# Neighbourhood attention of a hybrid backbone: key, value and bias loads thirteen steps later in GpSimd's order, and the position bias added by VectorE instead of TensorE

## The chip, the cores and the metric

One Trainium2 chip, eight cores, one launch. Each core has TensorE (PE), VectorE (DVE), ScalarE (ACT), GpSimd (POOL) and SyncE (SP), an on-chip memory (SBUF) and eight PSUM banks of 128 x 512 fp32. The cores share nothing while they work. The metric is the device time in microseconds of the slowest core, as the median of the runs.

## The reference

Two layers act on context tokens ("p", 32 x 256) and on noisy latent tokens ("s", 2 x 2048 on a grid 64 wide), width 1024. Every sub-layer is `x + gate * rmsnorm(f(rmsnorm(x) * (1 + scale) + shift))`. Layer 0 mixes by a Fourier transform, layer 1 by attention; both end in a SwiGLU feed-forward. The latent tokens of layer 1 use neighbourhood attention with 16 heads of 64:

```
s_loc = einsum('brqhd,brikhd->bhrqik', qg, kb) * scale + bias      # bias: learned by relative position, NEG_INF outside the window
s_ctx = einsum('brqhd,bnhd->bhrqn', qg, ck) * scale                # 512 cached context keys, no bias
p = softmax(concatenate([s_loc, s_ctx]))
out = einsum('bhrqik,brikhd->brqhd', p_loc, vb) + einsum('bhrqn,bnhd->brqhd', p_ctx, cv)
```

## The kernel before, in words

Each core has 1024 context tokens and a patch of 512 latent tokens with a halo of 288. Everything is written out by hand: one program per engine, each a sequence in fixed order, tied to the others by semaphores. A stage is named by its tokens and its place: `p.f`, `s.f` (Fourier), `p.0`, `s.0` (feed-forward of layer 0), `p.a`, `s.a` (attention), `p.1`, `s.1` (feed-forward of layer 1).

The sample's attention (`attend_s`, four generators: L697 on TensorE, L1162 on ScalarE, L1585 on VectorE, L1759 on GpSimd) is woven into the up projection of p.1. `ffn_up("p.1", ...)` has 88 groups of eight 128x512 matmuls (L445): 22 columns fc of the hidden layer, each with a gate group and an up group for either token block. After every group each engine takes one step of its `attend_s`. Groups 1 to 16 are fc 0 to 3 (first block 0, then block 1, gate and up by turns); from group 17 on each fc has two gate groups, then two up groups. Step 1 is the corner scores; step 2 + 7 hp + u is part u of head pair hp (8 pairs, u = 0 to 6):

- TensorE, `scores` (L713): for u < 4 two matmuls against 128 cached keys, one per head (L721); for u = 4, 5, 6 first two matmuls that copy the bias table through an identity into the two score banks (L730, `ident` times `bm`), then four of local keys on top (L737). Then `weigh` (L744) of an earlier part: values (L761, L774) and denominators (L765, L779). The two score banks (ring `sc`) are one part's; the next part needs both free.
- ScalarE: one exponential per head out of a score bank (L1179), which frees it. Of the gate groups it computes a tanh (L980).
- VectorE: of each up group two products (L1360, L1365), which free the banks of gate and up group; of the attention a reciprocal (L1594) and a product (L1601) in u = 0, 1, 2 of the next pair.
- GpSimd issues the loads. `load8` (L1706) fetches the weights of one fc into a ring `w8` of four slots, in the trace `w`, once TensorE is done with the slot's last user. `pair(hp)` (L1760) fetches the cached keys and values of a head pair and its two bias tables: `ck` and `cv` have two slots each, `bm` four, so pair hp + 2 waits for pair hp.

```
                for hp in range(8):
                    for u in range(7):
                        if u == 1 and hp < 7:
                            pair(hp + 1)
                        yield
```

GpSimd runs its steps in the loop of `ffn_up` (L1718): load fc 0 to 3, take 16 steps, then for each fc one load and four steps. Its steps are only an order: it goes on as far as its waits let it. The bias `bm` is bf16, [128 keys, 3 parts, 512]; the local scores of a part cover all 512 columns of a bank in two pieces, laid out by `local_parts` (L298).

Of the kernel before, what the change touches and what calls it, by code (L numbers as in the profile page):

```python
# [11 lines left out]
ALU = mybir.AluOpType  # L12
# [36 lines left out]
class Ring:  # L49
# [25 lines left out]
    def before(self, name):  # L75
# [4 lines left out]
        return sig.of(key)  # L80


SIGS = ("mm", "sq", "hT", "qT", "kT", "sg", "sgd", "kTs", "msb", "lnv", "rstd", "evA", "evD", "prod", "tn", "xup", "bias", "dvec",
        "ca", "bbf", "fdc", "dcfix", "pT", "lnr", "rec", "oO", "stg", "xn", "xsq", "xln", "xrs", "xab", "xuv", "xu", "xsc",
        "cst", "sct", "l_c", "l_g", "l_b", "l_s", "l_f", "l_xo", "l_xh", "l_dx", "l_bmc", "out")

# [1 line left out]
def emit(nc, T, counting):  # L88
# [34 lines left out]
    with ExitStack() as st_:  # L123
        banks = [st_.enter_context(nc.psum_tensor("ps%d" % i, [128, 512], F32))[:, :] for i in range(8)]

        sig = {}
        for name in list(SIGS) + ["w8_%d" % i for i in range(4)] + ["wd_%d" % i for i in range(2)] + ["wx_%d" % i for i in range(4)] + \
# [3 lines left out]
            s = T.setdefault(name, Sig(name))  # L131
# [9 lines left out]
        MM, SQ, HT, QT, KT, SG, MSB = (sig[n] for n in ("mm", "sq", "hT", "qT", "kT", "sg", "msb"))  # L141
        LNV, RSTD, EVA, EVD, PROD, TN, XUP = (sig[n] for n in ("lnv", "rstd", "evA", "evD", "prod", "tn", "xup"))
        BIAS, DVEC, CAS, BBF, FDC, DCF = (sig[n] for n in ("bias", "dvec", "ca", "bbf", "fdc", "dcfix"))
        PT, LNR, REC, OO, STG = (sig[n] for n in ("pT", "lnr", "rec", "oO", "stg"))
        XN, XSQ, XLN, XRS, XAB, XUV, XU, XSC = (sig[n] for n in ("xn", "xsq", "xln", "xrs", "xab", "xuv", "xu", "xsc"))
        CST, SCT, SGD, KTS = sig["cst"], sig["sct"], sig["sgd"], sig["kTs"]
        L_C, L_G, L_B, L_S, L_F, L_XO, L_XH, L_DX, L_BMC, OUT = (
            sig[n] for n in ("l_c", "l_g", "l_b", "l_s", "l_f", "l_xo", "l_xh", "l_dx", "l_bmc", "out"))
        L_XP = [sig["l_xp%d" % i] for i in range(8)]
# [18 lines left out]
        ident = sb("ident", 5824, (128,))  # L168
# [21 lines left out]
        tn = ring("tn", [sb("tn%d" % i, O_TN + 2048 * i, (512,), F32) for i in range(3)])  # L190
        sg = ring("sg", [sb("sg%d" % i, O_SG + 2048 * i, (512,), F32) for i in range(2)])
# [91 lines left out]
        def landed(r, pre, name):  # L283
            return sig["%s_%d" % (pre, r.number(name))].of(name)
# [89 lines left out]
        def pe_program(pe):  # L374
# [322 lines left out]
            def attend_s():  # L697
# [15 lines left out]
                def scores(hp, u):  # L713
                    x = ("s", hp, u)
                    b = [open_in(sc, x + (0,)), open_in(sc, x + (1,))]
                    if u == 0:
                        pe.wait_ge(*landed(ck, "ck", hp))
                    if u < 4:
                        for h in range(2):
                            po = h * 64  # L720
                            m = pe.matmul(b[h], lhsT=ck.tile(hp)[po:po + 64, u * 128:(u + 1) * 128], rhs=qT_s[po:po + 64, hp],  # L721
                                          start=True, stop=True)
                        m.then_inc(*MM.up(("sc",) + x))
                        if u == 3:
                            ck.ended(hp, MM, ("sc",) + x)
                        return
                    for h in range(2):
                        if u == 4:
                            pe.wait_ge(*landed(bm, "bm", (hp, h)))
                        pe.matmul(b[h], lhsT=ident, rhs=bm.tile((hp, h))[:, u - 4], start=True, stop=False, skip_group_check=True)  # L730
                    for kt, ko, c0, q0, q1 in local_parts(u):
                        for h in range(2):
                            po = h * 64
                            q = qT_s[po:po + 64, hp]
                            q = halo_cols(q) if q0 < 0 else q[:, q0:q1]
                            n = 128 if q0 < 0 else q1 - q0
                            m = pe.matmul(b[h][:, c0:c0 + n], lhsT=kT_s[kt][po:po + 64, hp, ko:ko + 128], rhs=q,  # L737
                                          start=False, stop=True, skip_group_check=True)
                    m.then_inc(*MM.up(("sc",) + x))
                    if u == 6:  # L740
                        for h in range(2):
                            bm.ended((hp, h), MM, ("sc",) + x)

                def weigh(hp, u):  # L744
                    x = ("s", hp, u)
# [143 lines left out]
        def act_program(act):  # L889
# [272 lines left out]
            def attend_s():  # L1162
                act.wait_ge(*XUP.of(("p.a", 1, 7)))
                for h in range(2):
                    act.wait_ge(*MM.of(("cor", h)))
                    act.activation(out=pt_c[0:32, h], in_=sc.tile(("cor", h))[0:32, 0:256].rearrange("p (a b) -> p a b", a=8),
                                   func=AF.Exp).then_inc(*PT.up(("cor", h)))
                    sc.ended(("cor", h), PT, ("cor", h))
# [3 lines that stand above are left out]
                        x = ("s", hp, u)  # L1172
                        t = pt_s.take(x)
                        ev = pt_s.before(x)
                        if ev:
                            act.wait_ge(*ev)
                        act.wait_ge(*MM.of(("sc",) + x))
                        for h in range(2):
                            act.activation(out=t[:, h], in_=sc.tile(x + (h,)), func=AF.Exp).then_inc(*PT.up(x + (h,)))  # L1179
                            sc.ended(x + (h,), PT, x + (h,))  # L1180
                        yield
                for _ in range(3):
                    yield
# [69 lines left out]
        def dve_program(dve):  # L1253
# [331 lines left out]
            def attend_s():  # L1585
                yield

                def recip(hp, half):
                    n = ("s", hp, half)
                    if half == 0:  # L1590
                        rec_s.take(("s", hp))
                        dve.wait_ge(*MM.of(("pv", "s", hp, 6)))
                    h = slice(256 * half, 256 * half + 256)
                    dve.reciprocal(out=rec_s.tile(("s", hp))[:, h], in_=st.tile(("s", hp))[:, h]).then_inc(*REC.up(n))  # L1594

                def finish(hp):
                    for half in range(2):
                        n = ("s", hp, half)
                        h = slice(256 * half, 256 * half + 256)
                        dve.wait_ge(*REC.of(n))  # L1600
                        dve.tensor_tensor(out=qT_s[:, hp, h], in0=ot.tile(("s", hp))[:, h], in1=rec_s.tile(("s", hp))[:, h],  # L1601
                                          op=ALU.mult).then_inc(*OO.up(n))
                    ot.ended(("s", hp), OO, ("s", hp, 1))
                    st.ended(("s", hp), OO, ("s", hp, 1))

                for hp in range(8):
                    for u in range(7):
                        if hp > 0 and u in (0, 1):
                            recip(hp - 1, u)
                        if hp > 0 and u == 2:  # L1610
                            finish(hp - 1)
                        yield
                for u in range(2):
                    recip(7, u)
                    yield
                finish(7)
                yield
# [87 lines left out]
        def pool_program(pool):  # L1705
# [53 lines left out]
            def attend_s():  # L1759
# [21 lines left out]
                pool.wait_ge(*MM.of(("v", "s.a", 3, 6)))  # L1781
                pair(0)
                yield
                pool.wait_ge(*XUP.of(("p.a", 1, 7)))
                for hp in range(8):
                    for u in range(7):
                        if u == 1 and hp < 7:
# [329 lines left out]
```

## Time and profile before

| | us |
|---|---|
| three runs | 1400.18, 1397.40, 1400.77 |
| median | 1400.18 |
| the profiled execution | 1398.63 |
| its span on the slowest core (core 2) | 1397.1 |
| spans of the eight cores | 1386.0 to 1397.1 |
| TensorE busy, core 2 | 1259.0 |
| ScalarE busy, core 2 | 585.0 |
| VectorE busy, core 2 | 505.1 |
| mean granted clock of TensorE, core 2 | 0.974 |

The profile is of one execution, on its slowest core, and its span runs from the first to the last instruction. Busy times are shares of that span; for TensorE they are modelled from pipelined matmuls, so that neighbours overlap: eight 128x512 matmuls listed with 1.90 us follow each other so that the next work starts after 1.73 to 1.83 us. "Idle" time in brackets is the time before an instruction in which its engine had nothing, with what ended it. The granted clock is the share of full speed (2.4 GHz) that TensorE was given; half of it is 1.2 GHz.

### The profile page before, as it was taken

How to read it: one execution, taken by the hardware profiler on the slowest of the kernel's cores; microseconds unless marked ns; L12 is line 12 of the kernel's file. 1: busy time of each engine (PE TensorE's matmuls, PEld its weight loads, DVE VectorE, ACT ScalarE, POOL GpSimd, SP SyncE). 2: the span in 40 equal slices, each digit the busy share in tenths (PEclk: the TensorE clock that was granted, in tenths of full speed). 3: DMA queues.
4: the chain of work that ended last, by engine and by line, in shares of the span. 5: the costliest groups of instructions: out<-in, count | busy, mean ns of one | idle time of the engine just before them, and what ended most of it. 6: DMA issues, size and time to landing. Idle time of an engine off the chain costs nothing.

```text
span 1397.1 us, 21998 instructions; the slowest of 8 cores (1386.0 to 1397.1 us)
## 1 busy us (share of the span) xinstructions
PE 1259.0 (90%) x7450; PEld 615.4 (44%) x7450; DVE 505.1 (36%) x904; ACT 585.0 (42%) x1078; POOL 129.3 (9%) x249
## 2 busy tenths in 40 slices
PE   1289899999999989999879999989899999999895
PEld 0144345444444445555434544644334444444342
DVE  0378771732200183210454330924244433017103
ACT  1577466631112363112467645744344214342121
POOL 1000100011100001101000000111111010101000
PEclk9999879999999999999999999999999999999997
DMA  9956953458865647855735543565365344939961
GB/s 176 242 138 153 151 141 61 75 98 146 150 109 93 102 77 125 142 86 93 138 77 116 132 86 58 101 99 87 65 118 91 57 76 78 164 62 175 212 109 60
DMA packets 48970, 157.85 MB, mean 113 GB/s; under 512 B 5953, under 2 KB 12129, under 8 KB 48610
## 3 DMA queue, kind: packets, MB, share of 16 engines
q0 software_dynamic: 34752, 124.17, 52.6%
q1 hardware_dynamic: 14114, 32.28, 6.9%
q8 instruction: 66, 1.08, 0.3%
q14 instruction: 38, 0.31, 0.1%
HBM read 265.91 MB, written 14.68 MB: 201 GB/s over the span
## 4 chain that ended last, share of the span: by engine, by line
PE 74%; DMA 9%; issue 6%; DVE 5%; ACT 5%; SPq 1%; DVEq 0%; POOL 0%; ACTq 0%; POOLq 0%
PE ps L445 32%; PE ps L484 17%; PE ps L509 5%; PE ps L622 5%; DMA w<-guW 4%; DMA Xp<-xT_p 3%; DVE tn L1307 2%; PE ps L639 2%; PE ps L403 1%; PE ps L567 1%; PE ps L532 1%; PE ps L392 1%; PE ps L413 1%; PE ps L672 1%; PE ps L593 1%
## 5 line engine op out<-in xcount | busy, mean ns | idle before, releaser
L445 PE MATMUL ps<-hT_p,w 128*128 128x512 bf16 x1408 | 323.4, 383 | 8.1 <-DMA w<-guW 7.6
L445 PEld LDWEIGHTS ps<-hT_p,w 128*128 128x128 bf16 x1408 | 132.6, 98 | 172.7 <-issue 26.1
L445 PE MATMUL ps<-hT_s,w 128*128 128x512 bf16 (+1 forms) x880 | 168.7, 348 | 11.9 <-DMA w<-guW 9.0
L961 ACT ACTIVATE sq<-ps 128x512 bf16<-128x512 f32 x112 | 64.0, 571 | 250.3 <-PE ps L484 202.2
L484 PE MATMUL ps<-act_p,wd 128*128 128x512 bf16 x704 | 157.2, 379 | 0.0
L982 ACT ACTIVATE sg<-ps 128x512 f32<-128x512 f32 (+1 forms) x110 | 61.3, 559 | 224.6 <-PE ps L445 224.4
L445 PEld LDWEIGHTS ps<-hT_s,w 128*128 128x128 bf16 x880 | 86.6, 99 | 88.7 <-issue 20.6
L484 PEld LDWEIGHTS ps<-act_p,wd 128*128 128x128 bf16 x704 | 68.6, 98 | 82.1
L1369 DVE TENSOR_TENSOR act_s<-sg,ps 128x512 bf16<-128x512 f32 (+1 forms) x66 | 40.1, 608 | 134.4 <-PE ps L445 129.7
L1179 ACT ACTIVATE pT_s<-ps 128x512 bf16<-128x512 f32 x112 | 60.7, 595 | 56.1 <-PE ps L737 30.5
L484 PE MATMUL ps<-act_s,wd 128*128 128x512 bf16 (+1 forms) x440 | 81.2, 342 | 2.1 <-DMA wd<-dW 2.0
L1307 DVE TENSOR_TENSOR tn<-msb_s,rst 128x512 f32<-128x512 f32 (+1 forms) x48 | 29.1, 607 | 136.5 <-ACT rst L906 136.3
L1369 DVE TENSOR_TENSOR act_p<-sg,ps 128x512 bf16<-128x512 f32 x44 | 30.2, 687 | 123.6 <-PE ps L445 94.7
L1710 POOL DMA_DIRECT2D w<-guW x66 | 35.1, 535 | 347.1 <-PE ps L445 160.7
L980 ACT ACTIVATE sg<-ps 128x512 f32<-128x512 f32 x44 | 26.3, 597 | 87.6 <-PE ps L445 87.6
L622 PE MATMUL ps<-hT_p,w 128*128 128x512 bf16 x256 | 61.5, 390 | 0.0
L413 PE MATMUL ps<-hT_p,ones 128*128 128x512 bf16 x64 | 29.2, 465 | 35.4 <-ACT hT_p L1013 23.6
L484 PEld LDWEIGHTS ps<-act_s,wd 128*128 128x128 bf16 x440 | 42.9, 98 | 38.0 <-issue 2.8
L1307 DVE TENSOR_TENSOR tn<-msb_p,rst 128x512 f32<-128x512 f32 x64 | 43.7, 683 | 38.8 <-ACT rst L906 38.2
L1365 DVE SCALAR_TENSOR_TENSOR act_p<-sg,ps 128x512 bf16<-128x512 f32 x44 | 30.3, 688 | 72.5 <-PE ps L445 70.6
L1266 DVE TENSOR_TENSOR modT<-ps,adaB 128x2 f32<-128x2 f32 x96 | 10.6, 153 | 119.0 <-PE ps L392 94.9
L1311 DVE SCALAR_TENSOR_TENSOR Xp<-tn,dv,Xp 128x512 f32<-128x512 f32 x64 | 48.1, 751 | 6.7
(161 smaller groups left out, 1660.3 us busy)
## 6 DMA issues: line engine op xcount, KB each, us to landing
w<-guW POOLq DMA_DIRECT2D x77, 512.0 KB, 6.6
w<-adaW POOLq DMA_DIRECT2D x48, 512.0 KB, 8.7
wd<-dW POOLq DMA_DIRECT2D x28, 704.0 KB, 7.4
stage<-xtok_s SPq DMA_DIRECT2D x16, 512.0 KB, 22.0
w<-qkW POOLq DMA_DIRECT2D x16, 512.0 KB, 5.5
bm<-BM POOLq DMA_DIRECT2D x16, 384.0 KB, 6.4
wx<-guW POOLq DMA_DIRECT2D x11, 512.0 KB, 13.8
Xp<-xT_p SPq DMA_DIRECT2D x8, 512.0 KB, 29.6
```

The lines of the kernel that those rows point to most:

```text
L413: m = pe.matmul(b[:, 0:w], lhsT=ones, rhs=hT_t[stg_[0], blk][:, c], start=c == 0, stop=c == 7)
L445: m = pe.matmul(b[:, 0:w], lhsT=wt[:, half, dc], rhs=hT_t[g, blk][:, dc], start=dc == 0, stop=dc == 7)
L484: m = pe.matmul(b[:, 0:w], lhsT=wt[:, fc], rhs=act_t[stg_][:, fc, cols(g, blk)], start=fc == 0, stop=fc == NFC - 1)
L509: m = pe.matmul(b[:, 0:w], lhsT=wt[:, a, ic], rhs=src(ic, blk), start=ic == 0, stop=ic == 7)
L622: m = pe.matmul(b[:, 0:w], lhsT=wt[:, a, ic], rhs=hT_t[g, blk][:, ic], start=ic == 0, stop=ic == 7)
L961: act.activation(out=t, in_=psum.tile(n)[:, 0:w], func=AF.Square).then_inc(*SQ.up(x))
L982: act.activation(out=t, in_=psum.tile(n)[:, 0:w], func=AF.Silu).then_inc(*SG.up(n))
L1179: act.activation(out=t[:, h], in_=sc.tile(x + (h,)), func=AF.Exp).then_inc(*PT.up(x + (h,)))
L1307: dve.tensor_tensor(out=t, in0=msb_t[g, blk][:, c], in1=rst.tile(x)[:, 0:w], op=ALU.mult).then_inc(*TN.up(n))
L1311: dve.scalar_tensor_tensor(out=X(g, c, blk), in0=t, scalar=gtg[:, c:c + 1], in1=X(g, c, blk), op0=ALU.mult, op1=ALU.add).then_inc(*XUP.up( ...
L1369: dve.tensor_tensor(out=a, in0=t, in1=psum.tile(n)[:, 0:w], op=ALU.mult).then_inc(*PROD.up((stg_, fc, blk)))
L1710: pool.dma_start(out=w8.tile(name), in_=src.rearrange("p (a b c) -> p a b c", a=2, b=8)).then_inc(*sig["w8_%d" % w8.number(name)].up(name, ...
```

## The change

It has two parts. In GpSimd's program a wait on `XUP` goes and thirteen empty steps stand in front of the loop that calls `pair`. And the bias leaves TensorE: L730 is dropped, the local scores overwrite their bank, and in VectorE's `attend_s` two additions per part add `bm` to the score banks in place, with a new semaphore `bsum`, on which ScalarE's exponentials of u = 4, 5, 6 wait. The `bm` tiles are now freed by VectorE.

```
@@ pe_program, attend_s, scores
-                    for h in range(2):
-                        if u == 4:
-                            pe.wait_ge(*landed(bm, "bm", (hp, h)))
-                        pe.matmul(b[h], lhsT=ident, rhs=bm.tile((hp, h))[:, u - 4], start=True, stop=False, skip_group_check=True)
                     for kt, ko, c0, q0, q1 in local_parts(u):
...
                             m = pe.matmul(b[h][:, c0:c0 + n], lhsT=kT_s[kt][po:po + 64, hp, ko:ko + 128], rhs=q,
-                                          start=False, stop=True, skip_group_check=True)
+                                          start=True, stop=True)
                     m.then_inc(*MM.up(("sc",) + x))
-                    if u == 6:
-                        for h in range(2):
-                            bm.ended((hp, h), MM, ("sc",) + x)
@@ act_program, attend_s
                         for h in range(2):
+                            if u >= 4:
+                                act.wait_ge(*BSUM.of(x + (h,)))
                             act.activation(out=t[:, h], in_=sc.tile(x + (h,)), func=AF.Exp).then_inc(*PT.up(x + (h,)))
@@ dve_program, attend_s
                         if hp > 0 and u == 2:
                             finish(hp - 1)
+                        if u >= 4:
+                            x = ("s", hp, u)
+                            for h in range(2):
+                                if u == 4:
+                                    dve.wait_ge(*landed(bm, "bm", (hp, h)))
+                                if h == 0:
+                                    dve.wait_ge(*MM.of(("sc",) + x))
+                                b = sc.tile(x + (h,))
+                                dve.tensor_tensor(out=b, in0=b, in1=bm.tile((hp, h))[:, u - 4], op=ALU.add).then_inc(
+                                    *BSUM.up(x + (h,)))
+                                if u == 6:
+                                    bm.ended((hp, h), BSUM, x + (h,))
                         yield
@@ pool_program, attend_s
                 pair(0)
                 yield
-                pool.wait_ge(*XUP.of(("p.a", 1, 7)))
+
+                for _ in range(13):
+                    yield
                 for hp in range(8):
```

What the thirteen steps do to GpSimd's order. Before, from the loads of pair 2 on (`ck_150` to `bm_147`; pair 3 is `ck_151` to `bm_149`; `w_0_75` and the others are the four weight slots, here of fc 4, 5):

```order
L1765 DMA ck_150<-ckT 128x512
L1770 DMA cv_152<-cv 128x512
L1778 DMA bm_146<-BM 128x1536
L1778 DMA bm_147<-BM 128x1536
L1710 DMA w_0_75<-guW 128x2048
L1765 DMA ck_151<-ckT 128x512
L1770 DMA cv_153<-cv 128x512
L1778 DMA bm_148<-BM 128x1536
L1778 DMA bm_149<-BM 128x1536
L1710 DMA w_1_76<-guW 128x2048
```

Now, the same place, which follows pair 1 directly as before:

```order
L1717 DMA w_0_75<-guW 128x2048
L1717 DMA w_1_76<-guW 128x2048
L1772 DMA ck_150<-ckT 128x512
L1777 DMA cv_152<-cv 128x512
L1785 DMA bm_146<-BM 128x1536
L1785 DMA bm_147<-BM 128x1536
L1717 DMA w_2_77<-guW 128x2048
L1717 DMA w_3_78<-guW 128x2048
L1772 DMA ck_151<-ckT 128x512
L1777 DMA cv_153<-cv 128x512
```

The weights of fc 4 and 5 stood behind pairs 2 and 3 and stand in front of pair 2; those of fc 6 and 7 stand in front of pair 3. Further on pair 4 stands behind fc 9, pair 5 behind fc 10, pair 6 behind fc 12, pair 7 behind fc 14; before they stood behind fc 5, 7, 9 and 11.

TensorE, step u = 4 of head pair 1 between two groups of fc 2 weights, before:

```order
L445 MATMUL ps<-hT_p_68,w_2_77 128x512 x8
L730 MATMUL ps<-bm_148,ident 128x512
L730 MATMUL ps<-bm_149,ident 128x512
L737 MATMUL ps<-qT_s,kT_s_143 128x256 x4
L761 MATMUL ps<-pT_s_158,cv_153 64x512 x2
L765 MATMUL ps<-pT_s_158,ones 64x512 x2
L445 MATMUL ps<-hT_p_68,w_2_77 128x512 x8
```

and now:

```order
L445 MATMUL ps<-hT_p_68,w_2_77 128x512 x8
L733 MATMUL ps<-qT_s,kT_s_143 128x256 x4
L754 MATMUL ps<-pT_s_158,cv_153 64x512 x2
L758 MATMUL ps<-pT_s_158,ones 64x512 x2
L445 MATMUL ps<-hT_p_68,w_2_77 128x512 x8
```

The two identity matmuls are gone and the rest stands as it did. VectorE, steps u = 4, 5, 6 of head pair 0, now (before, these rows are the same without those of L1615):

```order
L1355 SCALAR_TENSOR_TENSOR sg_94<-sg_94,ps 128x512
L1360 SCALAR_TENSOR_TENSOR act_p_73<-sg_94,ps 128x512
L1615 TENSOR_TENSOR ps<-ps,bm_146 128x512
L1615 TENSOR_TENSOR ps<-ps,bm_147 128x512
L1615 TENSOR_TENSOR ps<-ps,bm_146 128x512
L1615 TENSOR_TENSOR ps<-ps,bm_147 128x512
L1355 SCALAR_TENSOR_TENSOR sg_95<-sg_95,ps 128x512
L1360 SCALAR_TENSOR_TENSOR act_p_73<-sg_95,ps 128x512
L1615 TENSOR_TENSOR ps<-ps,bm_146 128x512
L1615 TENSOR_TENSOR ps<-ps,bm_147 128x512
L1589 RECIPROCAL rec_s_161<-ps 128x256
```

L1355 and L1360 here are L1360 and L1365 of the kernel before. In a step that follows an up group the two additions stand behind both products; in one that follows a gate group they stand alone.

## Rows read from the trace of the kernel before

**Rows 1.** The page: the span, and busy time by engine.
```profile
span 1397.1 us, 21998 instructions; the slowest of 8 cores (1386.0 to 1397.1 us)
...
PE 1259.0 (90%) x7450; PEld 615.4 (44%) x7450; DVE 505.1 (36%) x904; ACT 585.0 (42%) x1078; POOL 129.3 (9%) x249
```

**Rows 2.** Chain that ended last, in order of time: start us, us, what.
```profile
915.78 7.55 DMA ck<-ckT
...
985.01 9.80 DMA w<-guW
...
1013.73 7.71 DMA w<-guW
```

**Rows 3.** Waits, 900 to 1120 us, cores 0 and 4: total us, times, longest.
```profile
PE ps L445 <- DMA w<-guW: 8.7, 2, 5.8
...
PE ps L445 <- DMA w<-guW: 5.7, 2, 3.8
```

**Rows 4.** Timeline of POOL: start us, us, instruction, idle time before it.
```profile
933.26 0.54 POOL L1765 DMA_DIRECT2D ck<-ckT  x1 [13.24 <-PE ps L721]
...
953.46 0.53 POOL L1765 DMA_DIRECT2D ck<-ckT  x1 [4.11 <-PE ps L721]
...
973.65 0.54 POOL L1765 DMA_DIRECT2D ck<-ckT  x1 [8.31 <-PE ps L721]
...
983.97 1.06 POOL L1778 DMA_DIRECT2D bm<-BM  x2 [5.21 <-PE ps L737]
985.01 1.08 POOL L1710 DMA_DIRECT2D w<-guW  x2
1002.40 0.54 POOL L1765 DMA_DIRECT2D ck<-ckT  x1 [16.31 <-PE ps L721]
...
1013.73 1.08 POOL L1710 DMA_DIRECT2D w<-guW  x2
1024.34 0.54 POOL L1765 DMA_DIRECT2D ck<-ckT  x1 [9.53 <-PE ps L721]
```

**Rows 5.** Timeline of PE at the first of the two weight waits.
```profile
994.95 3.57 PE L445 MATMUL ps<-hT_p,w 128*128 128x512 bf16 x8 [5.94 <-DMA w<-guW]
...
998.99 2.54 PE L445 MATMUL ps<-hT_p,w 128*128 128x512 bf16 x8
```

**Rows 6.** Windows: length, busy us (instructions) by engine, granted clock, DMA share, GB/s.
```profile
984.00:1003.20 19.20, 13.26 (x65) 4.70 (x65) 6.64 (x8) 5.98 (x12) 2.62 (x5) 0.82 0.53 96
...
1025.10:1098.00 72.90, 72.89 (x463) 29.91 (x462) 26.98 (x36) 33.20 (x62) 7.96 (x15) 1.00 0.50 88
```

**Rows 7.** Timeline of PE: steps u = 5, u = 6, then u = 0.
```profile
937.21 1.90 PE L445 MATMUL ps<-hT_p,w 128*128 128x512 bf16 x8
...
939.47 0.39 PE L737 MATMUL ps<-qT_s,kT_s 64*128 64x384 bf16 x4
939.79 0.30 PE L774 MATMUL ps<-pT_s,V_s 128*64 128x256 bf16 x2
...
940.35 1.90 PE L445 MATMUL ps<-hT_p,w 128*128 128x512 bf16 x8
...
942.62 0.39 PE L737 MATMUL ps<-qT_s,kT_s 64*128 64x384 bf16 x4
...
943.50 1.90 PE L445 MATMUL ps<-hT_p,w 128*128 128x512 bf16 x8
945.33 0.39 PE L721 MATMUL ps<-qT_s,ck 64*128 64x512 bf16 x2
```

**Rows 8.** Timeline of DVE and ACT in the step u = 6 of rows 7.
```profile
942.36 0.69 DVE L1365 SCALAR_TENSOR_TENSOR act_p<-sg,ps 128x512 bf16<-128x512 f32 x1 [1.77 <-PE ps L445]
...
943.11 1.08 ACT L1179 ACTIVATE pT_s<-ps 128x512 bf16<-128x512 f32 x2 [2.06 <-PE ps L737]
```

**Rows 9.** The page, groups of instructions: busy us, mean ns of one, idle before.
```profile
L1179 ACT ACTIVATE pT_s<-ps 128x512 bf16<-128x512 f32 x112 | 60.7, 595 | 56.1 <-PE ps L737 30.5
...
L1311 DVE SCALAR_TENSOR_TENSOR Xp<-tn,dv,Xp 128x512 f32<-128x512 f32 x64 | 48.1, 751 | 6.7
```

More of the change, by code:

```diff
@@ L80, in before @@
         return sig.of(key)
-SIGS = ("mm", "sq", "hT", "qT", "kT", "sg", "sgd", "kTs", "msb", "lnv", "rstd", "evA", "evD", "prod", "tn", "xup", "bias", "dvec",
+SIGS = ("mm", "sq", "hT", "qT", "kT", "sg", "sgd", "kTs", "bsum", "msb", "lnv", "rstd", "evA", "evD", "prod", "tn", "xup", "bias", "dvec",
         "ca", "bbf", "fdc", "dcfix", "pT", "lnr", "rec", "oO", "stg", "xn", "xsq", "xln", "xrs", "xab", "xuv", "xu", "xsc",
@@ L145, in emit @@
         XN, XSQ, XLN, XRS, XAB, XUV, XU, XSC = (sig[n] for n in ("xn", "xsq", "xln", "xrs", "xab", "xuv", "xu", "xsc"))
-        CST, SCT, SGD, KTS = sig["cst"], sig["sct"], sig["sgd"], sig["kTs"]
+        CST, SCT, SGD, KTS, BSUM = sig["cst"], sig["sct"], sig["sgd"], sig["kTs"], sig["bsum"]
         L_C, L_G, L_B, L_S, L_F, L_XO, L_XH, L_DX, L_BMC, OUT = (
```

## The prediction

> **What bounds the kernel now.** I read the page first. TensorE is busy for 90% of the span of the slowest core [rows 1], so a matmul that goes away, or a stall of TensorE that goes away, is worth its own length unless something else takes the place. Next the chain that ended last, in order of time: inside the stretch where the sample's attention is woven into the up projection p.1 (915 to 1098 us) it leaves TensorE three times, each time for a DMA: once for ck at the start, and twice for w<-guW, issued at 985.01 and 1013.73 [rows 2]. The waits of the other cores say the same: the two weight waits cost between 5.7 us of idle TensorE (core 4) and 8.7 us (core 0), with two waits on each of the eight [rows 3]. The GpSimd timeline says why [rows 4]: the weight loads issued at 985.01 stand in GpSimd's order behind a pair of bm loads that waited 5.21 us for L737, the last local score of a head pair. The slots of the weights had long been free. The TensorE timeline shows the price [rows 5]: idle 5.94 us, then eight matmuls in 3.57 us where eight take 1.90 [rows 7], and the next eight in 2.54. The windows put the granted clock at 0.82 between 984 and 1003.2 and at 1.00 from 1025 on [rows 6].
>
> **Part A, the loads thirteen steps later.** Removed is one wait on XUP, which had nothing to wait for: in rows 4 no ck load names VectorE, and pair 1 still directly follows pair 0. What moves are pairs 2 to 7, four loads each (ck, cv and two bm), 24 loads in all. They now stand two to four weight loads later. Pair 2 used to be tried right after pair 1, blocking the fc 4 weights until step 8; now it follows fc 5. Pairs 3 to 7 come after a weight load that itself can only be issued once TensorE has finished the group that last used the slot, and by then the bm tiles are free too: pair 3 needs step 15 of attention and stands after a load that needs group 16; pair 4 needs step 22 and follows group 24; pair 5, 29 and 28; pair 6, 36 and 36; pair 7, 43 and 44. So weights are issued when their slot is free and have some twelve groups to land.
> What that gives: the ck loads of rows 4 beat once per head pair of seven steps. Undisturbed the beat is 953.46 - 933.26 = 20.20 us and 973.65 - 953.46 = 20.19. With the stalls it is 1002.40 - 973.65 = 28.75 and 1024.34 - 1002.40 = 21.94. The excess is 8.55 + 1.74 = **10.3 us** on this core, the slow clock included. The wait for ck at the start (7.55 us to landing) is not touched, as pair 0 stays where it is.
> Next to be late would be pair 2. It goes out after fc 5, whose slot is free after group 12, about 953.5 in the old times (the ck row at 953.46 was released by the scores of step 12). Landing as slowly as the first ck, 7.55 us, it is there at 961.0; its first score stands 20.2 us after the one of step 9 at 945.33 [rows 7], at 965.5. That leaves 4.5 us, less about 1 us for the steps that become shorter. I cost it at nothing.
>
> **Part B, bias on VectorE instead of TensorE.** Removed: 48 ident matmuls, two in each of 24 steps (u = 4, 5, 6 of eight head pairs). Before, from the start of the w group to the first local score: 939.47 - 937.21 = 2.26 us. Without the ident matmuls the local scores follow the group directly, as the cached scores do in step u = 0: 945.33 - 943.50 = 1.83 us. 0.43 us each, x24 = 10.3 us of TensorE time [rows 7].
> Added: 48 VectorE additions of 128x512, PSUM in and PSUM out, with one bf16 input. The trace has no VectorE operation that writes PSUM. Nearest are the L1365 products, 0.69 us with one input in PSUM [rows 8], and above them L1311 with 0.751 us [rows 9]; from below nothing speaks for less than 0.6. I take 0.69, which the same number of elements and the PSUM input share. 48 x 0.69 = 33 us of VectorE, hidden as work: from 1025.1 to 1098 VectorE is busy 26.98 of 72.90 us [rows 6], and 24 additions make it 43.5. But each pair of additions stands between the scores and the exponentials that free the two score banks, and TensorE needs both banks for the next step. So the length of the chain counts:
> Times from the start of a w group. The local scores start at 1.83. ScalarE's exponentials started 943.11 - 942.62 = 0.49 us after the first local score [rows 7, 8], so VectorE can start at 2.32. Two additions: 3.70. The second exponential starts about 0.1 later and takes 0.595 [rows 9]: 4.40, and TensorE can go on at 4.5. TensorE itself: the rest of the step after the first local score is (939.79 - 939.47) + (940.35 - 939.79) = 0.88, so the next group starts at 2.71 and the next scores could start at 2.71 + 1.83 = 4.54. In the steps with a gate group it just fits.
> In the steps with an up group VectorE first does the product L1365, which starts 942.36 - 940.35 = 2.01 after the group and ends at 2.70. The additions then end at 4.08, the exponential at 4.78, TensorE goes on at about 4.88: **0.34 us** of wait. Half of the 24 steps are such: 12 x 0.34 = 4.1 us. No wait in the others. B nets 10.3 - 4.1 = **6.2 us**.
> Queued behind VectorE's new waits are L1360 and L1365 of the next group; the PSUM bank of a gate group is wanted four groups later, over 10 us on, so a delay of 1.4 us reaches nobody. The bm tiles are now freed by VectorE, some 2 us later than before; by Part A GpSimd asks for them later than that, except pair 6 by about a step. SP's queue is untouched.
>
> **Sum.** 10.3 + 6.2 = 16.5 us. The profiled execution took 1398.63 us, of which 1397.1 is span: 1382.1. The median of the runs, 1400.18, is 1.55 us above the profiled one, and from it I count: **1383.7 us**. Behind the attention everything keys on TensorE's progress, so it moves forward as a whole.
> Bounds: with no waits in B at all the gain is 20.6, 1379.6. With 0.751 per addition the gate steps wait 0.08 and the up steps 0.46: 6.5 us in all, B nets 3.8, 1386.1.
>
> **Rivals.**
> (1) The chain is longer than I add up, and the banks come so late that TensorE waits 0.4 to 0.5 us in every one of the 24 steps: B nets nothing, A stays: 1400.2 - 10.3 = 1389.9 us. For it: the margin in gate steps is 0.04 us, and no row shows how long a VectorE write into PSUM takes. Against: every duration used is from a neighbouring row.
> (2) Pair 2 or a later one lands late and TensorE stalls once as it did at 989: 8.5 us lost, 1392.2. For it: in rows 4 loads issued in a bunch landed slowly (9.80 us for w). Against: the 3.5 us margin worked out above.
> (3) Slower. The short waits in the 24 steps pull the clock down in the attention stretch. A group at the lower clock takes 3.57 instead of 1.90 us [rows 5, 7]; if that befell the w group of each of the 24 steps it would cost 24 x 1.67 = 40 us against a gain of 16.5: 1423.8. It decides from 10 slow groups on. Against it: rows 6 and 7 show TensorE without a gap at 1.00, and the waits I expect are 0.3 us, where the clock fell after an idle time of 5.94.
> The Trainium skill, TensorE: Matmul & The Clock Gate, section "A second HAM failure mode: psum-queue depth-cycling", speaks for this rival: a matmul kernel that cycled through its PSUM queue had TensorE idle briefly between groups often enough for the clock to swing between its two levels. No run here shows it yet; by that rule the time would be that of rival 3.
> (4) Both (1) and (2): 1398.4, no difference. Within 0.3% (4.2 us) is about what a measurement of this kernel cannot tell from no change.
>
> **How the numbers follow.** My forecast and its bounds 0.62, rival 1 0.20, rival 2 0.10, rival 3 0.04, rival 4 0.04. The range runs from 1378 (no waits in B, less the 1.5 us by which runs differ) to 1392.5 (rivals 1 and 2); outside are rivals 3 and 4 and a tail of each bound. Faster by over 0.3%: 0.92; within: 0.04; slower: 0.04.
>
> **What would show it.** In the profile after: the two waits for w<-guW in the attention stretch gone on every core, GpSimd's bm loads waiting a step (about 3 us) at most where they waited 5.21, and the granted clock there at 1.00 after the first ck. VectorE has 48 new rows of about 0.69 us, PSUM to PSUM. TensorE's wait for ScalarE before the local or next scores: about 0.3 us in a dozen steps, near none in the others. The beat per head pair falls from 20.2 us to 20.2 - 3 x 0.43 + 1.5 x 0.34 = 19.4. I am wrong if the beat is 20 or more, if additions take over 0.8 us, or if a ck or cv load ends a wait of TensorE beyond the first.

## The result and the profile after

Four runs of the changed kernel gave 1384.92, 1387.09, 1387.87 and 1577.32 us; in the last one a whole die ran at a lower clock, and such runs are left out of every median and comparison here. The median of the other three is 1387.09. Beside runs of the kernel before (median 1398.87 us) the ratio is **0.9912 [0.9889, 0.9935]**: 12.3 us faster (9.1 to 15.5, the ends of the interval times 1398.87). Run a second time in a later set of runs, the same kernel gave 1385.11 against 1400.70, ratio 0.9890 [0.9876, 0.9904]: 15.4 us (13.4 to 17.4). The forecast was 1383.7, or 16.5 us: more than the first interval allows, and inside the second. The profiled execution took 1384.92 us, and its slowest core was core 2, as before.

The page, to be laid beside rows 1 (the span, then busy us, share and instructions by engine):

```profile
span 1383.4 us, 22021 instructions; the slowest of 8 cores (1374.0 to 1383.4 us)
...
PE 1253.3 (91%) x7402; PEld 612.1 (44%) x7402; DVE 534.1 (39%) x952; ACT 587.8 (42%) x1078; POOL 129.3 (9%) x249
```

TensorE has 48 instructions fewer, VectorE 48 more and 29.0 us more work. The view of one line's instructions shows the additions (duration in ns min/median/max, first and last start):

```profile
L1615 DVE TENSOR_TENSOR ps<-ps,bm x48: 689/691/700, 938.1 to 1079.8; 128x512 f32<-128x512 f32 x48
...
who waited for it (us, times):
  ACT pT_s L1174: 36.2, 24
```

So an addition from PSUM into PSUM takes 0.691 us, the 0.69 that was borrowed from the product in rows 8. TensorE is not among those that waited for it, because ScalarE's exponential stands between them; TensorE's waits are in the waits of core 2, 900 to 1110 us (total us, times, longest):

```profile
PE ps L721 <- DMA ck<-ckT: 3.4, 1, 3.4
POOL bm L1785 <- DVE ps L1615: 2.5, 1, 2.5
...
PE ps L754 <- ACT pT_s L1174: 1.2, 1, 1.2
```

Compare with rows 3: no line `PE ps L445 <- DMA w<-guW` is left, on this core or on any other. The wait for the first ck stays. GpSimd's wait for a bm tile is down from 5.21 us [rows 4] to one of 2.5 us. New, and not forecast, is 1.2 us at L754 (1.1 or 1.2 on every core).

GpSimd's timeline (start us, us, instruction, idle time before it), beside rows 4:

```profile
953.78 0.53 POOL L1717 DMA_DIRECT2D w<-guW  x1 [3.78 <-PE ps L721]
954.30 0.54 POOL L1772 DMA_DIRECT2D ck<-ckT  x1
...
1002.50 1.13 POOL L1785 DMA_DIRECT2D bm<-BM  x2 [2.46 <-DVE ps L1615]
```

From pair 2 on each ck now stands right behind a weight load and goes out with it, and the weights go out singly. The prediction put pair 2's ck at 953.5 in the old times; it is the row at 954.30. The DMA view of 953 to 966 us has it landed 7.1 us later, at 961.4, and TensorE wants it at 965.25: 3.9 us to spare, where 3.5 were worked out.

TensorE's timeline, beside rows 7, with the scores of u = 5, u = 6, then u = 0. The groups of 938.23 and 943.86 are gate groups, that of 941.14 an up group, as is the one of 935.52 ahead of them. The scores of a step need the banks that the additions and exponentials of the step before give back: those of 940.25 and 945.99 stand behind an up step, those of 942.97 behind a gate step.

```profile
938.23 1.90 PE L445 MATMUL ps<-hT_p,w 128*128 128x512 bf16 x8
940.25 0.40 PE L733 MATMUL ps<-qT_s,kT_s 64*128 64x384 bf16 x4
...
941.14 1.90 PE L445 MATMUL ps<-hT_p,w 128*128 128x512 bf16 x8
942.97 0.39 PE L733 MATMUL ps<-qT_s,kT_s 64*128 64x384 bf16 x4
...
943.86 1.90 PE L445 MATMUL ps<-hT_p,w 128*128 128x512 bf16 x8
945.99 0.39 PE L721 MATMUL ps<-qT_s,ck 64*128 64x512 bf16 x2 [0.23 <-ACT pT_s L1174]
...
965.25 0.39 PE L721 MATMUL ps<-qT_s,ck 64*128 64x512 bf16 x2
...
984.38 0.39 PE L721 MATMUL ps<-qT_s,ck 64*128 64x512 bf16 x2
...
1003.50 0.39 PE L721 MATMUL ps<-qT_s,ck 64*128 64x512 bf16 x2
```

A group is followed by its scores after 1.83 us where nothing waits. That holds behind the gate step (942.97 - 941.14 = 1.83), where there was a margin of 0.04 us only. Behind the up steps it is 2.02 and 2.13: waits of 0.19 and 0.30, where 0.34 were forecast. In this core's whole attention, read the same way, 14 scores are late by 2.3 us together, against a forecast of 12 x 0.34 = 4.1. Ten are late by 0.18 to 0.30: nine of the twelve behind up steps, and one behind a gate step. The other four are late by 0.03 or 0.04. The three up steps that cost next to nothing each come right after another up step. The last three rows are part u = 0 of three head pairs: the beat is 19.13 and 19.12 us, forecast 19.4, before 20.20. (The other undisturbed beats are 19.26, 19.19 and 19.13; it is 20.47 where the 1.2 us at L754 fall.)

Where the wait comes from is seen in VectorE's and ScalarE's timelines, first in the up step that begins at 935.52, then in the gate step of 938.23:

```profile
937.52 0.69 DVE L1360 SCALAR_TENSOR_TENSOR act_p<-sg,ps 128x512 bf16<-128x512 f32 x1 [2.20 <-PE ps L445]
938.13 1.29 DVE L1615 TENSOR_TENSOR ps<-ps,bm 128x512 f32<-128x512 f32 x2
940.76 1.30 DVE L1615 TENSOR_TENSOR ps<-ps,bm 128x512 f32<-128x512 f32 x2 [1.34 <-PE ps L733]
```

```profile
938.91 1.20 ACT L1174 ACTIVATE pT_s<-ps 128x512 bf16<-128x512 f32 x2 [3.40 <-DVE ps L1615]
...
941.55 1.19 ACT L1174 ACTIVATE pT_s<-ps 128x512 bf16<-128x512 f32 x2 [0.73 <-DVE ps L1615]
```

The order is the forecast one: product, two additions, two exponentials. But the first addition starts at 938.13, while the product, started at 937.52, lasts until 938.21, and two additions of 0.69 are listed with 1.29 or 1.30 together. Consecutive VectorE instructions overlap by some 0.08 us each, which a sum of durations leaves out.

The TensorE rows behind the wait for the first ck, and the windows (length, busy us (instructions) of PE, PEld, DVE, ACT, POOL, then granted clock, DMA share, GB/s), for most of the attention and for the 5.1 us around that wait's end:

```profile
925.02 3.60 PE L445 MATMUL ps<-hT_p,w 128*128 128x512 bf16 x8
...
929.09 2.60 PE L445 MATMUL ps<-hT_p,w 128*128 128x512 bf16 x8
```

```profile
932.00:1082.00 150.00, 147.34 (x940) 59.54 (x938) 91.73 (x129) 76.28 (x136) 20.16 (x38) 1.00 0.56 96
924.00:929.10 5.10, 4.62 (x13) 1.30 (x14) 0.00 (x0) 1.47 (x3) 0.00 (x0) 0.50 1.08 158
```

Around the first weight wait the clock was 0.82 [rows 6]; now it is 1.00 from 932 on, short waits and all. On this core it is at 0.50, the level of 1.2 GHz, only behind the 3.42 us of idle time at the first ck, where the next group takes 3.60 us and the one after it 2.60.

For a sum over all cores I cut each core's timeline at three instructions: the first corner score (L705), the last L509 and the last L484. The middle piece, **the stretch**, holds all that the change touches. Means over the eight cores:

| | start | stretch (lowest to highest core) | L509 to L484 | after it | span |
|---|---|---|---|---|---|
| before | 914.8 | 245.9 (241.1 to 249.8) | 214.3 | 17.8 | 1392.8 |
| after | 914.8 | 230.2 (228.8 to 231.7) | 215.8 | 18.1 | 1378.8 |

On core 2 the stretch went from 248.6 to 231.2: 17.4 us, against a forecast of 16.5 made from that core's rows. The mean core gained 15.7.

### The profile page after: what moved, and what is told of

The parts are those of the page before. It is cut to its first block, busy times and chain, and to the rows that moved or that the text cites. A ratio compares the mean times of both kernels' runs of the same rounds, so it can differ in the third digit from the quotient of the medians.

```text
span 1383.4 us, 22021 instructions; the slowest of 8 cores (1374.0 to 1383.4 us)
## 1 busy us (share of the span) xinstructions
PE 1253.3 (91%) x7402; PEld 612.1 (44%) x7402; DVE 534.1 (39%) x952; ACT 587.8 (42%) x1078; POOL 129.3 (9%) x249
## 4 chain that ended last, share of the span: by engine, by line
PE 75%; DMA 8%; issue 6%; ACT 5%; DVE 5%; SPq 1%; DVEq 0%; ACTq 0%; POOL 0%; POOLq 0%
PE ps L445 33%; PE ps L484 18%; PE ps L509 5%; PE ps L622 5%; DMA Xp<-xT_p 3%; DMA w<-guW 3%; DVE tn L1302 2%; PE ps L639 2%; PE ps L403 1%; PE ps L567 1%; PE ps L413 1%; PE ps L392 1%; PE ps L721 1%; PE ps L672 1%; PE ps L593 1%
## 5 line engine op out<-in xcount | busy, mean ns | idle before, releaser
L445 PE MATMUL ps<-hT_p,w 128*128 128x512 bf16 x1408 | 321.5, 381 | 0.5 <-DVE sg L1355 0.5
L445 PEld LDWEIGHTS ps<-hT_p,w 128*128 128x128 bf16 x1408 | 132.1, 98 | 163.8 <-issue 16.4
L445 PE MATMUL ps<-hT_s,w 128*128 128x512 bf16 (+1 forms) x880 | 172.7, 354 | 10.0 <-DMA w<-guW 7.8
L484 PE MATMUL ps<-act_p,wd 128*128 128x512 bf16 x704 | 157.2, 379 | 0.0
L445 PEld LDWEIGHTS ps<-hT_s,w 128*128 128x128 bf16 x880 | 87.5, 100 | 89.8 <-issue 23.1
L484 PEld LDWEIGHTS ps<-act_p,wd 128*128 128x128 bf16 x704 | 68.6, 98 | 82.1
L484 PE MATMUL ps<-act_s,wd 128*128 128x512 bf16 (+1 forms) x440 | 81.2, 342 | 2.5 <-DMA wd<-dW 2.5
L484 PEld LDWEIGHTS ps<-act_s,wd 128*128 128x128 bf16 x440 | 43.0, 98 | 38.2 <-issue 2.9
L1360 DVE SCALAR_TENSOR_TENSOR act_p<-sg,ps 128x512 bf16<-128x512 f32 x44 | 30.3, 688 | 42.7 <-PE ps L445 41.4
```

The costliest lines, as they stand in the source:

```text
L445: m = pe.matmul(b[:, 0:w], lhsT=wt[:, half, dc], rhs=hT_t[g, blk][:, dc], start=dc == 0, stop=dc == 7)
L484: m = pe.matmul(b[:, 0:w], lhsT=wt[:, fc], rhs=act_t[stg_][:, fc, cols(g, blk)], start=fc == 0, stop=fc == NFC - 1)
```

## The experiments

Ratios are against runs of the kernel before on the same chip; "stretch" is the mean over the cores of one profiled execution.

### The two parts alone

The loads thirteen steps later in the kernel before (loads_only):

```
-                pool.wait_ge(*XUP.of(("p.a", 1, 7)))
+                for _ in range(13):
+                    yield
```

> Only the first half of the change: the thirteen steps in GpSimd's order, the bias still by ident matmuls on TensorE. Theory (the two halves add up, and this one takes away the two waits for weights): the waits for w<-guW in the attention stretch vanish on all cores, the beat per head pair stays at 20.2 us everywhere, and the kernel is 7 to 10 us faster than before (about 1390). Rival (the gain of the whole change came from the shorter steps, the loads were hidden anyway): within 3 us of before, and a weight wait elsewhere in the stretch.

Measured: 0.9937 [0.9918, 0.9956], 8.8 us; stretch 237.7, 8.2 shorter. The waits for w<-guW are gone on all cores; the wait for the first ck is there on all (1.7 to 3.9 us). New on all is a wait of 1.1 us at L761, which is L754 of the changed kernel.

The bias on VectorE with the old order of loads (bias_only; the same two lines the other way round, in the changed kernel):

> Only the second half: VectorE adds the bias, GpSimd's order as before. Theory: the undisturbed beat falls from 20.20 to about 19.15 us, 8.4 us over eight head pairs, but the bm tiles come free about 1.5 us later (VectorE frees them) and the weights behind them are wanted sooner, so each of the two weight waits grows by 1.5 to 2.5 us: 4 to 6 us faster than before (about 1394), and a third weight wait may appear. Rival (the halves simply add): 8 us faster (about 1391), with the two waits no longer than before.

Measured: 0.9964 [0.9950, 0.9977], 5.0 us; stretch 239.4, 6.5 shorter. The waits of core 2, where the stall got longer and a third one came:

```profile
POOL bm L1785 <- DVE ps L1615: 32.5, 6, 5.6
...
PE ps L445 <- DMA w<-guW: 10.1, 3, 5.8
```

Before it was 7.6 us in two waits on this core. It is the only core with a third one. In the mean of the cores the weight waits grew from 6.8 to 8.4 us in all, some 0.8 each, where 1.5 to 2.5 each was expected; on core 0 they shrank, from 8.7 to 8.0. bm is now freed by VectorE, later in the step than by TensorE, and in the old order the weights stand behind that. So the second part alone loses a little that the first gives back: 8.2 + 6.5 = 14.7 against 15.7 together. Each part is a gain by itself, and the split of the sum is shown.

### Which step sets the chain

In adds_first VectorE takes its attention step, and so the additions, between the two products of an up group instead of behind them:

```
                             psum.ended(ng, SGD, n)
+                            step()
                             dve.wait_ge(*SGD.of(n))
...
-                    step()
+                    if half == 0 or stg_ != "p.1":
+                        step()
```

> The changed kernel, with VectorE's step taken between its two products of an up group, so that the additions no longer stand behind the second product. Theory (the 0.2 to 0.3 us by which the next scores start late after an up group come from the second product ahead of the additions): these scores start 1.83 us after their group as in the other steps, the beat falls from 19.15 to about 18.8 us, the stretch is 2 to 3 us shorter than in the changed kernel. Rival (the chain additions, exponentials itself is too long, the product plays no part): beat unchanged at 19.1. Second rival: the product now late holds a PSUM bank or a buffer of the gate, TensorE or ScalarE waits for it, and the beat grows.

Measured: 0.9863 [0.9841, 0.9884]; stretch 226.6, 3.6 less than after. VectorE, then TensorE, on core 4:

```profile
936.32 1.30 DVE L1617 TENSOR_TENSOR ps<-ps,bm 128x512 f32<-128x512 f32 x2 [2.53 <-PE ps L733]
937.52 0.68 DVE L1361 SCALAR_TENSOR_TENSOR act_p<-sg,ps 128x512 bf16<-128x512 f32 x1
```

```profile
936.69 1.90 PE L445 MATMUL ps<-hT_p,w 128*128 128x512 bf16 x7
938.52 0.39 PE L733 MATMUL ps<-qT_s,kT_s 64*128 64x384 bf16 x4
...
939.41 1.90 PE L445 MATMUL ps<-hT_p,w 128*128 128x512 bf16 x8
941.24 0.39 PE L733 MATMUL ps<-qT_s,kT_s 64*128 64x384 bf16 x4
```

Now the scores follow their group after 1.83 us; on core 2 seven are late by 0.03 to 0.10 and none by more. The product in front of the additions was the cause of the waits behind the up steps. The 1.2 us at L754 went as well, which nobody had forecast: the step that moved also holds the reciprocals and the product of the attention. So did a wait of 0.45 for L1355 at the end of the attention. These two and the 2.3 us of late scores come to 3.9 us on core 2, a little over the 3.6 measured.

### What a longer chain costs, and whether the clock falls

In add_twice each pair of additions is made a second time, behind a semaphore of its own, so that the bias counts double in the scores:

```
                                 dve.tensor_tensor(out=b, in0=b, in1=bm.tile((hp, h))[:, u - 4], op=ALU.add).then_inc(
+                                    *BSUM0.up(x + (h,)))
+                            for h in range(2):
+                                b = sc.tile(x + (h,))
+                                dve.wait_ge(*BSUM0.of(x + (h,)))
+                                dve.tensor_tensor(out=b, in0=b, in1=bm.tile((hp, h))[:, u - 4], op=ALU.add).then_inc(
                                     *BSUM.up(x + (h,)))
```

> The changed kernel with every addition made twice, so that the bias is counted double and the chain from the scores to the free banks is 1.3 us longer in each of the 24 steps. Theory (TensorE waits for that chain alone, and with no more than 0.3 us of slack in it): each of the 24 steps waits about 1.2 us more, the beat grows from 19.15 to about 22.8 us, the stretch by 27 to 31 us, and the granted clock stays at 1.00 since the waits are short. Rival (short repeated waits pull the clock down): the granted clock in the stretch falls clearly below 1, groups of 3.6 us appear after the waits, and the stretch grows by more than 45 us. Second rival (there is slack for it): under 20 us.

Measured: 1.0083 [1.0067, 1.0099]; stretch 256.6, 26.4 longer, just under the 27 to 31 expected. The waits and a window of core 2:

```profile
PE ps L733 <- ACT pT_s L1174: 18.5, 16, 1.4
PE ps L721 <- ACT pT_s L1174: 8.2, 7, 1.2
```

```profile
932.00:1125.00 193.00, 161.16 (x993) 66.96 (x1009) 130.43 (x190) 77.41 (x140) 21.16 (x40) 1.00 0.47 81
```

Two things follow. The chain is what TensorE waits for: 26.7 us in 23 waits of 1.0 to 1.4 us on this core, whose stretch grew by 26.4. (The two are not quite the same sum: the 2.3 us by which scores are late in the changed kernel are in the 26.7, and 1.0 us more at L767 is not.) And VectorE is still not the bound by its work: 130 of 193 us. Rival 3 falls: with waits about four times as long as the 0.30 us of the changed kernel, behind 23 of the 24 steps with additions, the granted clock stays at 1.00 and groups are listed with 1.90 us.

### The loads again: earlier and later

In ck_first the first ck is issued ahead of the weights of fc 3 (GpSimd takes its first attention step there; `pair` is cut into `keys`, the ck load, and `rest`):

```
                 for fc in range(sk):
+                    if stg_ == "p.1" and fc == 3:
+                        step()
                     load8(("gu", stg_, fc), guW[l * NFC + fc])
...
-                pair(0)
+                keys(0)
+                yield
+                rest(0)
```

> The changed kernel, with the first ck load issued one place earlier, ahead of the weights of fc 3 (cv and bm of pair 0 behind them). Theory (the wait for ck at the start of the attention, 2.1 to 4.3 us, is the ck load queued behind 512 KB of weights, and the slow clock after it costs another 2 us): the wait falls below 1 us, the two groups after it take 1.9 us each instead of 3.6 and 2.6, the stretch is 4 to 6 us shorter than in the changed kernel. Rival (the landing of about 7 us is not the queue but the latency of a DMA after a pause): ck lands no sooner than 6 us after its issue, and less than 1 us is gained.

Measured: 0.9853 [0.9831, 0.9875]; stretch 225.2, 4.9 less than after, and between 225.0 and 225.6 on all eight cores. GpSimd and TensorE on core 7:

```profile
921.93 0.53 POOL L1774 DMA_DIRECT2D ck<-ckT  x1 [5.80 <-PE ps L639]
922.45 0.54 POOL L1717 DMA_DIRECT2D w<-guW  x1
```

```profile
924.15 1.90 PE L445 MATMUL ps<-hT_p,w 128*128 128x512 bf16 x8
926.14 0.39 PE L721 MATMUL ps<-qT_s,ck 64*128 64x512 bf16 x2
926.47 1.90 PE L445 MATMUL ps<-hT_p,w 128*128 128x512 bf16 x8
```

Ahead of the 512 KB load the same ck is there by 926.14, 4.2 us after its issue; on core 2 before it landed after 7.55 us behind it [rows 2]. Over the eight cores the first score starts 4.1 to 4.6 us after the issue of ck, where it was 5.3 to 8.1 us before. Its wait is at most 0.5 us, and the groups behind it run at 1.90 us.

In shift17_from_pair2 pairs 2 to 7 come four steps later than in the changed kernel, pair 1 where it was:

```
                         yield
+                        if hp == 0 and u == 1:
+                            for _ in range(4):
+                                yield
```

> The changed kernel with pairs 2 to 7 four steps later still, pair 1 where it is; pair 2 then goes out behind the weights of fc 6. Theory (pair 2 had 3.9 us to spare in the changed kernel: issued at 954.3, landed after 7.1, wanted at 965.25; now it is issued 6.3 us later): TensorE waits once for ck on every core, for 2 to 4 us in step 16, and the slow clock after it costs up to 2 us more; the stretch is 2 to 6 us longer than in the changed kernel. Rival (loads issued apart from a bunch land faster): ck lands in 4 us and nothing is lost.

Measured: 0.9921 [0.9904, 0.9938]; stretch 232.5, 2.3 longer. Core 3, at pair 2 and at pair 4:

```profile
966.77 0.39 PE L721 MATMUL ps<-qT_s,ck 64*128 64x512 bf16 x2 [0.92 <-DMA ck<-ckT]
...
1007.12 0.39 PE L721 MATMUL ps<-qT_s,ck 64*128 64x512 bf16 x2 [2.03 <-DMA ck<-ckT]
...
1008.26 3.38 PE L445 MATMUL ps<-hT_p,w 128*128 128x512 bf16 x8
```

Every core waits for pair 2 (0.63 to 2.44 us) and for pair 4 (0.75 to 2.17). This bears out the mechanism of rival 2 and places its edge: the changed kernel stands 3.9 us on the good side of it, four steps on the bad side. It is milder than that rival had it, 2.3 us and not 8.5: ck landed here in 5.3 to 6.6 us on cores 1 and 3 (7.5 at pair 2 of core 2; 7.1 in the changed kernel), and only three of these sixteen waits, those of 2.03, 2.17 and 2.44 us, have a slow group behind them (3.38, 3.35 and 3.17 us). The score itself is listed with 0.39 us even there; the group behind it shows the clock. Another wait, of 2.19 us, is followed by groups of 1.90. That every pair could not be moved so far is argued only, from the order of GpSimd's program: pair 1 is wanted in step 9, but would stand behind the weights of fc 4, whose slot is free after group 10.

### Both improvements, and the changed kernel again

both is adds_first and ck_first together; after_again is the changed kernel unaltered, to learn whether the 1.5 us that the piece from L509 to L484 had grown came with the change.

> The changed kernel with both amendments: the first ck load ahead of the weights of fc 3, and VectorE's additions ahead of the second product. Theory (they cure different waits, so they add): the stretch takes 225.2 - 3.6 = 221.6 us on every core, 8.5 us less than in the changed kernel, and the kernel 24 us less than before (ratio about 0.983). Rival (what the additions gain was partly the same time): stretch 224 or more.

> The changed kernel once more, unaltered, beside the others on the same chip. Its attention stretch was 15.7 us shorter than before in the mean of the cores, but its runs only 12 us (interval 9 to 15.5). Theory (what lies outside the stretch varies from run to run by 1 to 3 us and was unlucky): ratio 0.987 to 0.990, the tail from the first output projection to the last down projection 214 to 216 us as before. Rival (the change itself lengthens what follows the stretch, by 1.5 to 2 us): the tail is 215.8 us in the mean again, against 214.3 before.

Measured: both 0.9828 [0.9814, 0.9842], 1376.56 us against 1400.70; stretch 222.0, so the two add up (230.2 - 3.6 - 4.9 = 221.7). It is faster than the kernel before and, by 8.6 us, than the changed kernel in the same set of runs. One new wait shows on one core: on core 5 (stretch 223.1) VectorE waits 0.94 us for the second bm tile of pair 0, and TensorE 0.91 us behind it. The piece from L509 to L484 measured 214.6 in after_again, and lies between 213.9 and 215.8 in all ten profiles without following any edit. The 1.5 us did not come back, and nothing ties it to the change.

| stretch, us | mean | cores | ratio to before |
|---|---|---|---|
| before | 245.9 | 241.1 to 249.8 | 1 |
| bias_only | 239.4 | 235.2 to 242.7 | 0.9964 |
| loads_only | 237.7 | 234.7 to 239.7 | 0.9937 |
| after | 230.2 | 228.8 to 231.7 | 0.9912 |
| after_again | 230.1 | 227.1 to 231.4 | 0.9890 |
| shift17_from_pair2 | 232.5 | 228.6 to 235.8 | 0.9921 |
| add_twice | 256.6 | 254.0 to 259.0 | 1.0083 |
| adds_first | 226.6 | 223.5 to 228.5 | 0.9863 |
| ck_first | 225.2 | 225.0 to 225.6 | 0.9853 |
| both | 222.0 | 221.7 to 223.1 | 0.9828 |

## Why the forecast held, and what was off in it

**Part A, 10.3 us.** Mechanism and place right: two weight waits gone on every core, bm waits at most 2.5 us, the clock at 1.00. The size was too large: alone it took 8.2 us off the mean core's stretch and 8.8 off the time. Two things are in the difference. A wait of 1.1 us came that the sum did not have (below). And the stalls differed from core to core (5.7 to 8.7 us in rows 3), while one core's were read. On that core the stretch shortened by 9.8 us, near the forecast, but partly by luck: the wait for the first ck, which part A does not touch, happened to be 1.1 us shorter in that execution (2.97 us where it was 4.08; 0.7 with the slow groups behind it).

**Pair 2 next to be late, cost nothing.** Right, with 3.9 us to spare; shift17_from_pair2 shows what lies behind that edge.

**Part B, 6.2 us.** Its first half, 0.43 us a step for the ident matmuls, and the price of 0.69 an addition were right. The term for the waits, 12 x 0.34 = 4.1, was too large; the late scores come to 2.3 us on core 2. Each wait was shorter, 0.19 to 0.30, and three of the twelve were next to nothing. The overlap of VectorE's instructions, 0.08 us each, is part of it: the chain added whole durations, and by it the additions end 4.08 us after the group, where the rows above give 938.13 + 1.29 - 935.52 = 3.90. That makes B worth 10.3 - 2.3 = 8.0 us on core 2. Alone it brought 6.5 us of the mean core's stretch, with longer weight stalls inside; added last, on top of loads_only, 7.5 (237.7 - 230.2).

**The sum.** Part A came out 2.1 us too large (10.3 for 8.2) and part B 1.3 us too small (6.2 for 7.5), so that 16.5 lies near the 15.7 of the mean core's stretch. That the two errors went opposite ways is luck.

**The step that missed** is "Next to be late would be pair 2", as the answer to what comes forward when the weight stalls go. Something else did, in the step of part u = 3 of head pair 4 (TensorE, core 2):

```profile
1012.28 0.41 PE L754 MATMUL ps<-pT_s,cv 128*64 128x512 bf16 x2 [1.20 <-ACT pT_s L1174]
```

VectorE in the seven microseconds ahead of it:

```profile
1004.73 1.76 DVE L1589 RECIPROCAL rec_s<-ps 128x256 f32<-128x256 f32 x1 [2.16 <-PE ps L782]
1006.40 0.63 DVE L1355 SCALAR_TENSOR_TENSOR sg<-sg,ps 128x512 f32<-128x512 f32 x1
1007.20 0.69 DVE L1360 SCALAR_TENSOR_TENSOR act_p<-sg,ps 128x512 bf16<-128x512 f32 x1 [0.17 <-DVE sg L1355]
1007.81 1.75 DVE L1589 RECIPROCAL rec_s<-ps 128x256 f32<-128x256 f32 x1
1009.47 0.63 DVE L1355 SCALAR_TENSOR_TENSOR sg<-sg,ps 128x512 f32<-128x512 f32 x1
1010.28 0.69 DVE L1360 SCALAR_TENSOR_TENSOR act_p<-sg,ps 128x512 bf16<-128x512 f32 x1 [0.17 <-DVE sg L1355]
1010.88 0.75 DVE L1596 TENSOR_TENSOR qT_s<-ps,rec_s 128x256 bf16<-128x256 f32 x2
```

The bracket names ScalarE, but L754 is the first weighing of the pair, and the exponentials it needs were written by 1010.11. By the kernel it also waits for the two PSUM banks that L1596 frees when it finishes the pair before, and L1596 is the later one: it ends at 1011.63, and L754 starts 0.65 us later. In adds_first the same product ends at 1001.88 and L754 starts 0.57 later, which there is just in time. VectorE runs for 6.9 us with hardly a gap because the groups of u = 1 and u = 2 are both up groups, so that four products stand among the two reciprocals and L1596. As the groups repeat by four and the parts by seven, that is so for pair 4 only. The additions don't do this: loads_only has the same wait, 1.1 us on every core, without them, and bias_only hasn't. It came with part A, which took away the second weight stall [rows 2, the load issued at 1013.73]. That stall stood in the very same step. VectorE, then TensorE, in the kernel before:

```profile
1021.84 0.75 DVE L1601 TENSOR_TENSOR qT_s<-ps,rec_s 128x256 bf16<-128x256 f32 x2
```

```profile
1021.58 1.89 PE L445 MATMUL ps<-hT_p,w 128*128 128x512 bf16 x8 [1.69 <-DMA w<-guW]
...
1023.72 0.41 PE L761 MATMUL ps<-pT_s,cv 128*64 128x512 bf16 x2
```

The product ends at 1022.59; 0.65 us later is 1023.24, and TensorE, held up by the weights, comes to L761 at 1023.72 only. Without the 1.69 us it would have been there at about 1022.0 and have had to wait for VectorE. So part of the stall's excess over the undisturbed beat, which the forecast counted whole, was standing in front of another wait.

**From the stretch to the time.** Core 2's stretch was 248.6 before, 238.8 in loads_only and 231.2 after: 9.8 us for part A (forecast 10.3, from this core) and 7.6 for part B on top of it (forecast 6.2; 8.0 less a wait for the first ck that was 0.4 us longer again). The time is set by whichever core comes last, and the starts of the stretch lie 10 us apart among the cores of one execution (909.4 to 919.3 in after_again). So the gain of the time, 12.3 and 15.4 us, lies nearer to the mean core's 15.7 than to core 2's 17.4; why the first set gave less than the second is not shown. The 0.2 to 0.3 us that all profiles with part B show behind the last L484 are not explained; ScalarE has a wait of 0.4 us for TensorE there (L896 for L403) that before and loads_only lack.

**The rivals.** 1: no, the chain fits in the gate steps but for one score late by 0.18 us, and the beat is 19.13. 2: no, but 3.9 us away. 3: no, neither here nor with waits of 1.0 to 1.4 us behind 23 of the 24 steps. The Trainium skill's page TensorE: Matmul & The Clock Gate, section "A second HAM failure mode: psum-queue depth-cycling", tells of brief idle times between groups that let the clock swing; the runs here show no such swing up to idle times of 1.4 us, as the window of add_twice has 1.00 over 193 us. By that rule the time would have been rival 3's, 40 us more; the waits cost about their own length. Longer single idle times, of 3.42 and 5.94 us, were each followed by groups at half the clock, but not every such one: bias_only, core 2, has a group at full clock behind 3.47 us.

```profile
1022.07 1.89 PE L445 MATMUL ps<-hT_p,w 128*128 128x512 bf16 x8 [3.47 <-DMA w<-guW]
```

## What to carry to other kernels

In an in-order queue of loads, ask of each load not when it is wanted but how long what stands ahead of it may wait for its slot: a load with a late condition ahead of one whose slot has long been free costs the second one's lead, and here 8 us. Both ends of the tolerable shift stood in the timeline here, one as the wait of the load behind, the other as landing time against first use.
When work moves from the engine that bounds to an idle one, its price is not its work (29 us here, nearly all hidden) but its place in the chain that hands buffers back; where an engine does several things per step, doing the one that others wait for first was worth 3.6 us.
When a stall is taken away, look at what stood in its shadow, and take the size of a stall from all cores rather than from the slowest.

## What the runs showed of the hardware

In the changed kernel an addition of 128x512 with PSUM in and out and one bf16 input takes 0.691 us (0.689 to 0.700), as long as the L1360 product that writes bf16 elsewhere, and the next independent VectorE instruction starts some 0.08 us before it ends.

In add_twice the clock stays at 1.00 through idle times of 1.0 to 1.4 us before each of 23 scores per core. Longer ones went both ways: behind 3.42 us (changed kernel) and 2.03 us (shift17_from_pair2, core 3) the next group took 3.60 and 3.38 us, behind 3.47 us (bias_only, core 2) 1.89. What decides between them is not shown.

A ck load of 128 KB issued right behind a 512 KB one of weights was in use 5.3 to 8.1 us after its issue, by core, in the kernel before; issued right ahead of it (ck_first), 4.1 to 4.6 us after.
